# First modulation weights as eight blocks of whole rows from two queues, and sixteen tiles of x loaded early

### Which function is being tuned?

```python
D_MODEL, BATCH, SEQ, N_MOD = 1024, 4, 4096, 6

c_act = jax.nn.silu(c)
mod = c_act @ w_ada[l] + b_ada[l]          # w_ada: 1024 x 6144
shift_a, scale_a, gate_a, shift_f, scale_f, gate_f = jnp.split(mod[:, None, :], N_MOD, axis=-1)
h = x * (1.0 + scale_a) + shift_a
y = hybrid_mixer(h, ...)    # h @ w_in; stick-breaking attention (8 heads) and gated linear attention (4 heads); h @ w_out
x = layer_norm(DEEPNORM_ALPHA * x + (1.0 + gate_a) * y, ln1_g[l], ln1_b[l])
h = x * (1.0 + scale_f) + shift_f
y = conv_glu_ffn(h, ...)
x = layer_norm(DEEPNORM_ALPHA * x + (1.0 + gate_f) * y, ln2_g[l], ln2_b[l])
```

### What does the change do?

The weights come as eight blocks of 128 whole rows of 2,048 columns, a ring of four buffers in the key area, even blocks on SyncE's queue and odd ones on ScalarE's. VectorE sums block by block over all four column groups. The value area holds the first sixteen tiles of x, loaded by four DMAs of four tiles each; only tiles from 16 on go through XT. The memset of the ones in VA moves behind the conversion of load 1 on GpSimd.

```diff
-    WAS = [x[:, c * 4096:(c + 1) * 4096].rearrange("p (k n) -> p k n", k=8) for x in (KTF, VAF) for c in range(2)]
+    WAS = [KTF[:, c * 2048:(c + 1) * 2048] for c in range(4)]
+    XV = [VAF[:, c * 2048:(c + 1) * 2048].rearrange("p (k n) -> p k n", k=4) for c in range(4)]
...
+    def x_tile(e, i):
+        if i < 16:
+            e.wait_ge(ring("ld_xv", i // 4), 16)
+            return XV[i // 4][:, i % 4, :]
+        e.wait_ge(ring("ld_xt", i % NXT), 16 * ((i - 16) // NXT + 1))
+        return XT[i % NXT]
...
# tensor_program
-            e.wait_ge(sm["su_dve"], 2 + 8 * (c + 1))
+            e.wait_ge(sm["su_dve"], 2 + 28 + c + 1)
...
# scalar_program
+        def load_wa(kc):
+            if kc >= 4:
+                e.wait_ge(sm["su_dve"], 2 + 4 * (kc - 3))
+            e.dma_start(out=WAS[kc % 4], in_=w_ada[kc * 128:(kc + 1) * 128, 0:2048]).then_inc(sm[f"ld_wa{kc % 4}"], 16)
+        load_wa(1)
+        load_wa(3)
         e.wait_ge(sm["ld_c"], 32)
...
+        load_wa(5)
+        load_wa(7)
...
# vector_program
-        for c in range(4):
-            e.wait_ge(sm[f"ld_wa{c}"], 16)
-            for kc in range(8):
-                e.wait_ge(su, 2 + 8 * c + kc)
+        e.wait_ge(su, 2)
+        for kc in range(8):
+            e.wait_ge(sm[f"ld_wa{kc % 4}"], 16 * (kc // 4 + 1))
+            for c in range(4):
+                wa = WAS[kc % 4][:, c * 512:(c + 1) * 512]
                 if kc == 0:
-                    vts(SACC[c], WAS[c][:, 0, :], CACT[:, 0:1], None, ALU.mult).then_inc(su, 1)
+                    vts(SACC[c], wa, CACT[:, 0:1], None, ALU.mult).then_inc(su, 1)
                 else:
-                    vstt(SACC[c], WAS[c][:, kc, :], CACT[:, kc:kc + 1], SACC[c], ALU.mult, ALU.add).then_inc(su, 1)
+                    e.wait_ge(su, 2 + 4 * (kc - 1) + c + 1)
+                    vstt(SACC[c], wa, CACT[:, kc:kc + 1], SACC[c], ALU.mult, ALU.add).then_inc(su, 1)
...
# vector_program and gpsimd_program, conversion of x
-                e.wait_ge(ring("ld_xt", i % NXT), 16 * (i // NXT + 1))
-                vts(dst, XT[i % NXT], MODP[:, 8 + kc:9 + kc], MODP[:, kc:kc + 1], ALU.mult, ALU.add).then_inc(sm["cv_d"], 1)
+                vts(dst, x_tile(e, i), MODP[:, 8 + kc:9 + kc], MODP[:, kc:kc + 1], ALU.mult, ALU.add).then_inc(sm["cv_d"], 1)
...
# gpsimd_program
-        e.wait_ge(sm["su_dve"], 34)
-        e.memset(VA[:, :, :, 64], 1.0).then_inc(sm["su_pool"], 1)
...
                 cvt(arg[1])
+                if arg[1] == 1:
+                    e.wait_ge(sm["cv_d"], 8)
+                    e.wait_ge(sm["cv_p"], 8)
+                    e.memset(VA[:, :, :, 64], 1.0).then_inc(sm["su_pool"], 1)
...
# sync_program
-        for c in (0, 1, 2, 3):
-            src = w_ada[:, c * 512:(c + 1) * 512].rearrange("(k p) n -> p k n", p=P)
-            e.dma_start(out=WAS[c], in_=src).then_inc(sm[f"ld_wa{c}"], 16)
+        for kc in (0, 2, 4, 6):
+            if kc >= 4:
+                e.wait_ge(sm["su_dve"], 2 + 4 * (kc - 3))
+            e.dma_start(out=WAS[kc % 4], in_=w_ada[kc * 128:(kc + 1) * 128, 0:2048]).then_inc(sm[f"ld_wa{kc % 4}"], 16)
...
         e.dma_start(out=XHT, in_=xht_d).then_inc(sm["ld_xh"], 16)
+        for g in range(4):
+            src = xt_d[g // 2, 4 * (g % 2):4 * (g % 2) + 4].rearrange("k p n -> p k n")
+            e.dma_start(out=XV[g], in_=src).then_inc(ring("ld_xv", g), 16)
...
# sync_program, load_x
-                if i >= NXT:
+                if i < 16:
+                    continue
+                if i >= 16 + NXT:
```

More of the change, by code:

```diff
@@ L700, in build_program @@
         ["ld_c", "ld_cb", "ld_xh", "ld_wga", "ld_wa0", "ld_wa1", "ld_wa2", "ld_wa3", "ld_brow",
-         "su_act", "su_dve", "su_pe", "su_pool", "ld_xt0", "ld_xt1", "ld_xt2", "ld_xt3", "cv_d", "cv_p", "cvh",
+         "su_act", "su_dve", "su_pe", "su_pool", "ld_xt0", "ld_xt1", "ld_xv0", "ld_xv1", "ld_xv2", "ld_xv3", "cv_d", "cv_p", "cvh",
          "ld_fm0", "ld_fm1", "ld_fm2", "ld_tm", "sr_a", "ha", "hd", "st_srh",
@@ L744, in tensor_program @@
         e.wait_ge(sm["su_dve"], 36)
-        e.wait_ge(sm["su_pool"], 8)
+        e.wait_ge(sm["su_pool"], 7)
         e.wait_ge(sm["ld_wga"], 32)
@@ L790, in av @@
             else:
+                e.wait_ge(sm["su_pool"], 8)
                 for b in (4, 5):
@@ L1896, in cvt @@
                 dst = HTO[:, kc, :] if r == 2 else HT[:, kc, r * 512:(r + 1) * 512]
-                e.wait_ge(ring("ld_xt", i % NXT), 16 * (i // NXT + 1))
-                e.tensor_scalar(out=dst, in0=XT[i % NXT], scalar1=MODP[:, 8 + kc:9 + kc], scalar2=MODP[:, kc:kc + 1],
+                e.tensor_scalar(out=dst, in0=x_tile(e, i), scalar1=MODP[:, 8 + kc:9 + kc], scalar2=MODP[:, kc:kc + 1],
                                 op0=ALU.mult, op1=ALU.add).then_inc(sm["cv_p"], 1)
```

### Where does the old version spend its time?

The page is one execution under the profiler, slowest core; times in us unless marked ns, Lnnn a source line. Parts: engine busy times, 40 slices in busy tenths (PEclk is TensorE's granted clock), DMA queues, the critical chain, the costliest instruction groups (busy, mean ns, idle before and its releaser), DMA issues.

```text
span 2441.4 us, 34075 instructions; the slowest of 8 cores (2411.5 to 2441.4 us)
## 1 busy us (share of the span) xinstructions
PE 1544.0 (63%) x9472; PEld 741.7 (30%) x9640; DVE 1127.1 (46%) x2164; ACT 1084.3 (44%) x1557; POOL 677.1 (28%) x535
## 2 busy tenths in 40 slices
PE   1588277742867529764546677875588836963883
PEld 1234133331433314332222333332233313421431
DVE  4234334452425525454124666543565426824753
ACT  0023146431655417753545687863689601500330
POOL 1100156343543325222001422112211033304323
PEclk9776589866878759996558898997899968986887
DMA  7441246213432345313100465442122352423332
GB/s 199 108 71 27 78 107 132 68 55 118 89 88 45 86 137 130 87 50 94 71 3 11 91 134 118 117 126 115 52 75 82 109 184 70 143 78 146 104 105 86
DMA packets 128346, 231.20 MB, mean 95 GB/s; under 512 B 25427, under 2 KB 35460, under 8 KB 126118
## 3 DMA queue, kind: packets, MB, share of 16 engines
q1 hardware_dynamic: 108886, 191.91, 25.3%
q0 software_dynamic: 19280, 37.10, 9.8%
HBM read 233.91 MB, written 32.15 MB: 109 GB/s over the span
## 4 chain that ended last, share of the span: by engine, by line
PE 36%; DVE 19%; issue 12%; DMA 12%; POOL 10%; ACT 9%; DVEq 1%; SPq 1%; ACTq 0%; POOLq 0%; another core or an unknown queue 0%
PE PP L726 26%; PE PP L730 7%; POOL ARENA L1854 6%; DMA ARENA<-xt 5%; DVE ARENA L1343 4%; DVE ARENA L1340 4%; DVE ARENA L1337 3%; DVE OACC L1340 3%; PE PP L798 2%; ACT ES L1152 2%; ACT ARENA L1152 2%; ACT WT L1152 2%; POOL ARENA L1915 2%; ACT SP L1152 2%; DMA VA<-w_ada 2%
## 5 line engine op out<-in xcount | busy, mean ns | idle before, releaser
L726 PE MATMUL PP<-ARENA 128*128 128x512 bf16 (+4 forms) x4306 | 973.4, 376 | 295.9 <-POOL ARENA L1898 129.0
L1854 POOL TENSOR_TENSOR ARENA<-ARENA 128x512 f32<-128x512 f32 (+2 forms) x286 | 443.3, 1554 | 1134.5 <-ACT ARENA L1152 302.2
L726 PEld LDWEIGHTS PP<-ARENA 128*128 128x128 bf16 (+3 forms) x4408 | 415.9, 102 | 814.7 <-issue 475.3
L1152 ACT ACTIVATE ES<-PP 128x1024 f32<-128x1024 f32 (+3 forms) x320 | 285.3, 892 | 401.2 <-PE PP L730 225.0
L1152 ACT ACTIVATE WT<-PP 128x1024 bf16<-128x1024 f32 (+3 forms) x320 | 285.4, 892 | 62.5 <-PE PP L730 60.8
L1152 ACT ACTIVATE SP<-ES 128x1024 bf16<-128x1024 f32 (+3 forms) x320 | 296.6, 927 | 0.1
L1152 ACT ACTIVATE ARENA<-ARENA 128x512 f32<-128x512 f32 (+1 forms) x330 | 207.7, 629 | 150.2 <-DVE ARENA L1340 126.4
L730 PE MATMUL PP<-SP,CBF 128*128 128x512 bf16 (+3 forms) x894 | 244.9, 383 | 14.4 <-ACT SP L1152 8.4
L726 PE MATMUL PP<-QT,KT 64*128 64x512 bf16 (+3 forms) x640 | 126.7, 383 | 172.0 <-ACT WT L1152 170.1
L1152 ACT ACTIVATE ARENA<-PP 128x512 f32<-128x512 f32 (+4 forms) x129 | 56.4, 465 | 309.5 <-PE PP L726 237.7
L798 PE MATMUL PP<-VA,WT 128*128 128x65 bf16 x2176 | 131.1, 203 | 28.8 <-DVE OACC L1340 28.4
(11 more groups left out here) (99 smaller groups left out, 1318.7 us busy)
## 6 DMA issues: line engine op xcount, KB each, us to landing
ARENA<-wd_s SPq DMA_DIRECT2D x132, 256.0 KB, 3.0
ARENA<-xt SPq DMA_DIRECT2D x96, 256.0 KB, 2.7
ARENA<-wg_s SPq DMA_DIRECT2D x66, 256.0 KB, 2.7
ARENA<-wu_s SPq DMA_DIRECT2D x66, 256.0 KB, 2.7
ARENA<-w_ada SPq DMA_DIRECT2D x64, 256.0 KB, 3.0
ARENA<-wfm POOLq DMA_DIRECT2D x48, 256.0 KB, 5.0
ARENA<-wtm POOLq DMA_DIRECT2D x12, 1024.0 KB, 8.7
ARENA<-w_down SPq DMA_DIRECT2D x44, 256.0 KB, 3.1
```

Of the source, the lines that this page charges most:

```text
L726: return e.matmul(out, lhsT=lhsT, rhs=rhs, start=start, stop=stop)
L1152: return e.activation(out=out, in_=in_, func=func, bias=bias, scale=scale)
L1854: return e.tensor_tensor(out=out, in0=in0, in1=in1, op=op)
```

### What were the times without the change?

| what | value |
|---|---|
| time, median of 3 runs | 2436.21 us (2434.97 to 2440.07) |
| time of the profiled execution | 2443.07 us |
| its span on the slowest core | 2441.4 us |
| spans of the 8 cores | 2411.5 to 2441.4 us |
| core 4 | span 2415.7 us, mean granted clock 0.824 |
| core 6 | span 2441.4 us, mean granted clock 0.809 |
| TensorE busy | 1544.0 us (63%) |
| VectorE busy | 1127.1 us (46%) |
| ScalarE busy | 1084.3 us (44%) |
| GpSimd busy | 677.1 us (28%) |

### Faster or slower?

Run time went down by 0.99%.

The changed kernel took 0.9901 of the time before, 95% interval 0.9879 to 0.9924: about 24 us less, 2412 us when 2436.21 is multiplied by the ratio. The profiled execution took 2412.49 us, with a span of 2410.9 us on its slowest core, core 5. Executions in which one die ran at a lower clock than the other are left out of every comparison here.

What follows compares the result with a forecast made beforehand. Modulation, then x through two buffers, were taken to bind in turn, with DMA transfer the other limit. Last conversion near 71 us in place of 98 gives 27 us, less 2 for the clock: 2411 us, range 2402 to 2422.

Steps and rivals of the forecast that it cites:

- The sum of 27 us up to the last conversion, less 2: At the x tiles: last conversion near 71 us in place of 98, 27 us; 2 us given back to a lower-clocked TensorE.
- the moved memset, the waiting pair and three round trips: After the early tiles, near 58 us: memset 1.24 us, one pair waits, three pairs at about 3.5 us, to near 71.
- the 2 us given back for a lower clock: Over the whole kernel: 2 us of the gain given back to a busier, lower-clocked TensorE.
- VectorE can start on the first megabyte and keep pace; after the last block about four steps stay: In the modulation: after the last block about four steps, 3.4 us, stay in place of thirteen.
- the weights in at 40 to 43 us and modulation ready near 47: At the start: weights landed at 40 to 43 us, modulation ready near 47 against 57.
- early tiles are converted as they land: At the sixteen early x tiles: each converted when it lands, the last near 58 us.
- the gain passes through nearly whole: After the last conversion: everything is chained through semaphores, so the 27 us should reach the end nearly whole.
- the strongest way to the other side: Later in the kernel: granted clock falls by about 0.016, taking back the whole gain, about 2440 us; slower had chance 0.03.
- the forecast's 10.3 MB up to 42 us: At the start: DMA moves 10.3 MB until 42 us, 94 to 99% busy, nearly all before the x tiles.

### Why was the prediction right in its total, and where it was wrong?

**The main cause.** The kernel is about 24 us faster because sixteen of the first 24 tiles of x no longer pass through two buffers, but are loaded early and wait. Before, a pair of tiles cost a load of 2.5 to 3 us and a conversion of 0.78 us one after the other; from the first writing of the modulation (MODP) to the issue of the next weights, those for GQ, lay 42.4 us (98.0 less 55.6, medians of the cores), now 21.1 (75.4 less 54.3). With the early tiles alone, and the weights as they were, that issue came at 77.1 and the ratio was 0.9919 (0.9888 to 0.9951). With the blocks of whole rows alone it came at 99.1, and the kernel took 2440.0 and 2446.3 us beside 2438.8 to 2448.5 before: no gain. In the changed kernel the blocks make room, since they need only the key area and leave the value area to x.

**The sum of 27 us up to the last conversion, less 2: right in its total, partly by luck.** 22.6 us were measured at the issue of the GQ weights and 24 by the ratio of the times, against 25 forecast. The last conversion ends near 76 and not 71 on the profiled core, so 22 us of the 27 came. Its parts on that core: MODP at 55.0, sixteen tiles in 7.4 us to 62.9 instead of 58, and from there to 76.0 the moved memset, the waiting pair and three round trips, 13 us as forecast. The 5 us that were missing there were nearly made up by what the forecast had not counted on: the 2 us given back for a lower clock were not lost, and the stretch behind the GQ load was 2.5 us shorter in the medians of one execution each; that these 2.5 us reached the end is not shown.

**The step that failed: "VectorE can start on the first megabyte and keep pace; after the last block about four steps stay", with the weights in at 40 to 43 us and modulation ready near 47.** It was ready at 55. VectorE began its sums at 20.2 us, later than before (18.0): a block on ScalarE's queue had landed at 9.0 us, but the first block in the order of the sums, asked for on SyncE's queue behind the constants, only at 20.1. It summed four blocks in one run to 29.9 us and stood idle 9.2 us. The last block landed at 45.3 us, and 4.5 us of steps stayed after it, near the 3.4 us forecast. Behind them came a cost that the prediction left out: the sums of all four column groups now finish together, so TensorE does its 32 small matmuls at the very end, 6.96 us, and VectorE waits 5.2 us for them, against 2.1 us before, when only the last eight were left. 45.3, 4.5 and 5.2 make the 55.0 us.

Why the second four blocks were late was shown by holding GpSimd's weight loads back until seven blocks were summed: a refilled block then landed 6.2 to 10.3 us after it was asked for instead of 15.4 to 16.9, the idle time fell to 2.5 us, the last block landed at 39.8 us, and MODP came at 48.0 in the median. Between 20 and 30 us the packets of those loads had taken 84.9% of the engines' time (the shares of all queues add up to 107%, so some of it overlaps). So most of the idle time was contention for the DMA engines, and not the ring of four buffers.

**Why that miss cost little.** With modulation ready 6.3 us earlier in that run, the GQ load was issued 2.9 us later and the ratio was 0.9918 (0.9889 to 0.9946), no better than 0.9901. The loads that had been moved out of the way of the weights then stood beside those of x, which VectorE awaited for 9.7 us to 61.5. In the changed kernel the DMA engines are at 0.96 of their time from 42 to 57 us, as forecast, and the last four early tiles land at 59.3 us. Their conversion ended at 62.9; by an estimate from these numbers (59.3 and two pairs of 0.93 us) an earlier modulation could have saved less than 2 us of that. The step "early tiles are converted as they land" failed for the first eight, which had landed by 53.1 us and had to wait for MODP at 55.0; the other eight landed at 56.7 and 59.3, before their turn, so all sixteen were converted without gaps.

**The way to the end.** The forecast that the gain passes through nearly whole held. From the issue of the GQ load to the first exponential of attention the medians were 95.5 us before and 93.0 after. A fall of the granted clock, the strongest way to the other side, did not come: the slowest core had 0.809 before and 0.822 after, and the mean of the eight cores was 0.820 before and 0.822 after. The price that the forecast put on such a fall, 25.7 us between two cores at 0.809 and 0.824, was mostly one early stretch: their first exponentials already lay 20.2 us apart (207.6 and 187.4 us), and from 98 to 208 us they had 0.74 and 0.89. It does not hold from core to core: after, the slowest core, 2410.9 us, had 0.822, and one at 0.819 took 2402.7. How much of the difference between 22.6 and 24 us is the clock is open, as the interval of the ratio (18.5 to 29.5 us) is wider than that.

**A page beside it.** The Trainium skill's "DMA: Bandwidth & Descriptors", section "Issuing engines are not separate DMA queues", says that loads begun by ScalarE, SyncE or GpSimd all run on the same 16 DMA engines and interleave, so more queues save only issue time. The traces agree: with weights on two queues the engines were at 1.02 of their time from 20 to 42 us, with one queue at 0.99, and the rate was 268 against 265 GB/s.

### What carries over to other kernels?

Where a small ring of buffers makes load and conversion alternate, buffers that are idle at that time are worth more than a better order of the bytes: here sixteen waiting tiles gave some 21 us, and the reordering alone gave none. Before counting on a producer to keep pace with its loads, list every queue that uses the DMA engines in the same stretch, and look what the last consumer still owes: summing all columns block by block moved 24 of the 32 small matmuls to the end. A wait that was shortened in a stretch where transfer was full came back here at the next tensor that shared it.

### What was not expected of the hardware?

**Two engines that convert side by side are slower.** The groups of the timeline by form (line, engine, operation, shapes, count, busy us, mean ns, idle before), after from 54 to 80 us:

```profile
...
L1915 POOL TENSOR_SCALAR ARENA<-VA,MODP 128x512 bf16<-128x512 f32 x8 | 7.4, 937 | 48.0 <-DVE MODP L1362 48.0
...
L1356 DVE TENSOR_SCALAR ARENA<-VA,MODP 128x512 bf16<-128x512 f32 x8 | 6.9, 927 | 0.2 <-DVE MODP L1362 0.2
...
```

and before, from 56 to 100 us, where the two engines mostly waited for loads:

```profile
...
L1898 POOL TENSOR_SCALAR ARENA<-ARENA,MODP 128x512 bf16<-128x512 f32 x12 | 9.5, 788 | 32.7 <-DMA ARENA<-xt 31.4 <-DVE MODP L1343 1.2
...
L1337 DVE TENSOR_SCALAR ARENA<-ARENA,MODP 128x512 bf16<-128x512 f32 x12 | 6.6, 546 | 32.1 <-DMA ARENA<-xt 31.9 <-DVE MODP L1343 0.2
...
```

The same conversion took VectorE 546 ns before and 927 in the run of eight, GpSimd 788 and 937. The area that the tiles lie in is not the reason: in the changed kernel a tile from one of the two buffers took VectorE 0.99 us at 62.19, while GpSimd worked, and 0.55 at 66.98 and 70.44, while GpSimd waited. The Trainium skill's "SBUF — State Buffer", section "SBUF: two separate sides", says that VectorE and GpSimd share a pair of ports, and that one of them holds it for a whole instruction while the other blocks, if VectorE's instruction runs in a two-port mode or, against a GpSimd instruction that reads SBUF, has two inputs there. No run here shows in which mode these conversions ran. The longer times agree with such waiting; but a pair of tiles took about 0.93 us, less than the 1.33 us of both times before added up, so the full recorded times don't exclude each other. No run here shows what the two wait for.

**A megabyte that GpSimd's queue wrote took about twice the engines' time of one of SyncE's.** GpSimd's loads read float32 and write bfloat16, and the trace counts the bytes written (1024 KB for the GV weights, which are 2048 KB in memory). From 20 to 30 us their packets took 84.9% of the engines' time for 1.37 MB, 62% a MB; SyncE's queue took 19.5% for 0.64 MB, 30% a MB. By the bytes read, 2.74 MB by an estimate that doubles the 1.37, it is 31% a MB, no more than SyncE's. A sum over the counted bytes, like the forecast's 10.3 MB up to 42 us, falls short of the load of the engines.

**Early weights delay the constants.** With two blocks asked for first on ScalarE's queue, the table load of ScalarE that waits for the constants began at 14.26 us on the profiled core, and at 7.25 before. The first block on SyncE's queue, behind the constants, landed at 20.1 us, and the first on ScalarE's at 9.0.
